# A decoder layer on one core: the MoE routers' logits computed with the router columns stationary, in four column groups

### What is the reference?

```python
x = x + cross_attend(rmsnorm(x, norm_mem), mem_k, mem_v, w_mem_q, w_mem_o)
xt = rmsnorm(x, norm_ffn)                    # (T, 1024)
lg = xt @ w_rg + b_rg                        # (T, 4)   groups
le = xt @ w_re + b_re                        # (T, 16)  experts
gid = argmax(lg); top-2 of the 4 experts of that group; softmax weights
# then sorting of the token-expert pairs into blocks of 128 rows, and the expert products
```

### What does the change do?

The router weights are held in 32 columns (20 used, the rest zero) and are the stationary operand. Piece k goes to the column group k % 4, so that the group sums of one tile stand on partitions 0-19, 32-51, 64-83 and 96-115 of a PSUM bank. VectorE copies them to `lq`; one product with `fold`, a matrix of zeros and ones, adds the four groups and turns the result back to rows by columns.

```diff
+    NQ = 32
+    QG = P // NQ
+        lq = g.sb("o_logits_by_group", [P, P], ctx=ctx)
+        fold = g.sb("o_fold", [P, NR], ctx=ctx)
-        wr = g.sb("o_w", [P, DK, NR], ctx=ctx)
+        wr = g.sb("o_w", [P, DK, NQ], ctx=ctx)
@@ sync: before the loads of wr
+            sp.wait_ge(s_wz, 1)
@@ tensor
             def logits(t):
                 copied(pe, t)
+                if t:
+                    pe.wait_ge(s_lq, t)
                 for k in range(DK):
-                    mm = nc.tensor.matmul(ps[:, LG, t * NR:(t + 1) * NR], hT[:, t % 2, k, :], wr[:, k, :],
-                                          start=(k == 0), stop=(k == DK - 1))
-                mm.then_inc(s_lt, 1)
+                    i = k % QG
+                    mm = nc.tensor.matmul(ps[i * NQ:(i + 1) * NQ, PR, 0:P], wr[:, k, :], hT[:, t % 2, k, :],
+                                          start=(k < QG), stop=(k >= DK - QG))
+                mm.then_inc(s_lg, 1)
+
+            def folded(t):
+                if t == 0:
+                    pe.wait_ge(s_fold, 1)
+                pe.wait_ge(s_lq, t + 1)
+                nc.tensor.matmul(ps[:, LG, t * NR:(t + 1) * NR], lq[:], fold[:], start=True, stop=True).then_inc(s_lt, 1)
...
             for c in range(NT):
                 product(1, c)
                 if c >= 2:
                     turn(c - 2)
+                if c >= 4:
+                    folded(c - 4)
                 if c >= 3:
                     logits(c - 3)
             turn(NT - 2)
+            folded(NT - 4)
             logits(NT - 3)
             turn(NT - 1)
+            folded(NT - 3)
             logits(NT - 2)
+            folded(NT - 2)
             logits(NT - 1)
+            folded(NT - 1)
@@ scalar and vector, turned(t)
                 if t >= 2:
-                    act.wait_ge(s_lt, t - 1)
+                    act.wait_ge(s_lg, t - 1)
@@ vector
+            def group_logits(t):
+                dve.wait_ge(s_lg, t + 1)
+                if t:
+                    dve.wait_ge(s_lt, t)
+                nc.vector.tensor_copy(lq[:], ps[:, PR, 0:P]).then_inc(s_lq, 1)
...
+            nc.vector.memset(wr[:, :, NR:NQ], 0.0).then_inc(s_wz, 1)
+            for i in range(QG):
+                op = nc.vector.tensor_copy(fold[i * NQ:(i + 1) * NQ, :], g.ident[i * NQ:(i + 1) * NQ, i * NQ:i * NQ + NR])
+            op.then_inc(s_fold, 1)
...
                 add(1, t)
                 if t >= 2 and t % 2:
                     turned(t - 2)
                 normed(t)
+                if t >= 4:
+                    group_logits(t - 4)
+            group_logits(NT - 4)
             turned(NT - 2)
+            for t in range(NT - 3, NT):
+                group_logits(t)
             dve.wait_ge(s_lt, NT)
```

More of the change, by code:

```diff
@@ L2624, in stage_o_router @@
         ss = g.sb("o_ss", [P, NT], ctx=ctx)
-        wr = g.sb("o_w", [P, DK, NR], ctx=ctx)
+        lq = g.sb("o_logits_by_group", [P, P], ctx=ctx)
+        fold = g.sb("o_fold", [P, NR], ctx=ctx)
+        s_wz, s_fold, s_lg, s_lq = (g.sem("o_" + n) for n in ("w_zeroed", "fold_ready", "group_logits", "group_logits_read"))
+        wr = g.sb("o_w", [P, DK, NQ], ctx=ctx)
         rb = g.sb("o_bias", [P, NR], ctx=ctx)
@@ L2867, in turned @@
                 if t >= 2:
-                    dve.wait_ge(s_lt, t - 1)
+                    dve.wait_ge(s_lg, t - 1)
                 nc.vector.tensor_copy(hT[:, t % 2].rearrange("p k t -> p (k t)"),
```

### What did one profiled run look like?

How to read it: one execution, slowest core, us unless ns; L and a number is a source line. 1 busy time by engine, 2 the same in 40 slices (tenths; PEclk the granted TensorE clock), 3 DMA queues, 4 the chain that set the end, 5 groups by cost and what they waited for, 6 DMA issues and landing times. The chain is left out here.

```text
span 2262.2 us, 31015 instructions
## 1 busy us (share of the span) xinstructions
PE 2032.5 (90%) x11366; PEld 1763.2 (78%) x11367; DVE 1022.6 (45%) x1108; ACT 777.6 (34%) x1098; POOL 359.1 (16%) x496
## 2 busy tenths in 40 slices
PE   5999899997999999679996999889898599999991
PEld 4778799997888888449995789667687488877881
DVE  3213355543555655352323420435433555875662
ACT  3232122221343444340102221423321355775662
POOL 1000010010444444320100000000000011222112
PEclk9999999999999999789998999899997699999995
DMA  5211233332343332584336000544225376997885
GB/s 177 89 65 45 62 85 91 86 84 59 122 126 113 120 121 72 158 269 132 105 112 228 19 19 19 195 157 149 97 80 200 102 242 203 360 373 223 292 301 181
DMA packets 241894, 324.47 MB, mean 143 GB/s; under 512 B 14209, under 2 KB 159649, under 8 KB 241761
## 3 DMA queue, kind: packets, MB, share of 16 engines
q1 hardware_dynamic: 206756, 267.60, 35.4%
q0 software_dynamic: 6912, 25.17, 4.6%
q10 hardware_dynamic: 28144, 30.54, 3.8%
HBM read 250.45 MB, written 72.82 MB: 143 GB/s over the span
## 5 line engine op out<-in xcount | busy, mean ns | idle before, releaser
L322 PE MATMUL psum<-hT_high,t_w_high 128*128 128x352 f32 x576 | 188.0, 326 | 5.7 <-DVE t_w_low L918 5.7
L3200 ACT ACTIVATE e_w_high<-big 128x2048 fp32r<-128x2048 f32 x96 | 179.1, 1907 | 39.0 <-PEq L2616 26.3
L323 PE MATMUL psum<-hT_low,t_w_high 128*128 128x352 f32 x576 | 186.7, 324 | 0.0
L324 PE MATMUL psum<-hT_high,t_w_low 128*128 128x352 f32 x576 | 186.6, 324 | 0.0
L3284 DVE TENSOR_TENSOR e_w_low<-big,e_w_high 128x2048 fp32r<-128x2048 f32 x64 | 144.1, 2288 | 41.5 <-ACT e_w_high L3200 40.8
L3143 PE MATMUL psum<-e_w_high,e_xT_high 128*128 128x512 f32 x368 | 149.0, 405 | 7.6 <-DVE e_xT_low L3279 4.3
L3144 PE MATMUL psum<-e_w_low,e_xT_high 128*128 128x512 f32 x368 | 146.9, 399 | 0.0
L3145 PE MATMUL psum<-e_w_high,e_xT_low 128*128 128x512 f32 x368 | 146.5, 398 | 0.0
L322 PE MATMUL psum<-hT_high,s_w_high 128*128 128x352 f32 x384 | 131.7, 343 | 0.0
L323 PE MATMUL psum<-hT_low,s_w_high 128*128 128x352 f32 x384 | 124.2, 323 | 0.0
L324 PE MATMUL psum<-hT_high,s_w_low 128*128 128x352 f32 x384 | 124.2, 323 | 0.0
(11 more groups left out here) (481 smaller groups left out, 4798.5 us busy)
## 6 DMA issues: line engine op xcount, KB each, us to landing
big<-in_w_expert_gate SPq DMA_DIRECT2D x32, 1024.0 KB, 9.0
big<-in_w_expert_up SPq DMA_DIRECT2D x32, 1024.0 KB, 11.3
big<-in_w_expert_down SPq DMA_DIRECT2D x32, 1024.0 KB, 13.3
t_w<-in_w_in SPq DMA_DIRECT2D x24, 512.0 KB, 4.5
x_scr<-t_conv_out ACTq DMA_DIRECT2D x20, 512.0 KB, 4.3
gate_scr<-s_gate_tanh ACTq DMA_DIRECT2D x16, 528.0 KB, 3.3
m_gates<-gate_scr SPq DMA_DIRECT2D x16, 528.0 KB, 5.4
s_w<-in_w_gate SPq DMA_DIRECT2D x16, 512.0 KB, 4.1
```

The lines of the kernel that those rows point to most:

```text
L322: nc.tensor.matmul(out, ah, w_h, start=start, stop=False)
L323: nc.tensor.matmul(out, ah, w_l, start=False, stop=False)
L324: return nc.tensor.matmul(out, al, w_h, start=False, stop=stop)
L3200: return nc.scalar.activation(dst, src, ACT.Copy)
```

### What were the times without the change?

| what | value |
|---|---|
| median of 3 runs | 2267.14 us (2263.4 to 2268.39) |
| profiled execution, its own time | 2263.95 us |
| its span in the profile | 2262.2 us |
| TensorE busy | 2032.5 us, 90% of the span |
| VectorE busy | 1022.6 us, 45% |
| ScalarE busy | 777.6 us, 34% |
| granted TensorE clock, mean | 0.95 |
| last product of the projection to last logits | 1725.5 to 1742.0 us of the span |

### What was expected?

The prediction took TensorE, never idle in the output projection's second half, as the bound. Waiting 13, logits -1, tail +1.5 and clock +9 made about +22 us: 2288 us, range 2278 to 2301.

### Did it help?

New time over old: 1.0073, so slower.

The kernel took 2282.26 us (median of 4 runs, 2281.4 to 2285.29) against 2266.66 us for the kernel before in the same comparison. The ratio is 1.0073 with a 95% interval of 1.0055 to 1.009: slower by 15.6 us, or 12 to 20 us by the interval.

The account below looks back on a forecast made before the run.

Parts of the forecast that it names:

- The narrow products overlap: Output projection, second half: 16 logits passes in column groups overlap, 0.6 us instead of 1.86; with 0.25 fold, saves 1.0 a tile.
- The added wait: From the fifth tile, TensorE awaits VectorE's copy behind normalisation, released 5.1 us after the product; period 11.4 instead of 8.2 us.
- The clock falls in the pauses: TensorE's clock halves in most periods, in pauses of about 3.9 us, costing 2 to 4 us each: +9 us in all.
- The loop's sum: Projection's second half: 4 x 3.2 = 13 us of waiting, less 1.2 for the early tile, plus 9 for the clock.
- The tail: From the turn of tile 6 on, 16.4 us before: same wait, shorter logits, four copies and folds in a row, about +1.5.
- The whole delay reaches the end: After the projection: the experts wait for the router's table, so the whole delay of about 22 us reaches the kernel's end.
- The way to a faster kernel that the prediction named: VectorE gets ahead, no pauses: 6 tiles gain 1.0 us, the tail about 2 more, 2259 us; chance of faster 0.04.

### Why was the prediction right, and where it missed?

The main cause of the slower kernel is the order of VectorE's instructions. The changed kernel computes a tile's logits in four column groups, VectorE copies the group sums, and a small product, the fold, adds them up. The fold and the next tile's logits on TensorE need VectorE's copy of the group sums of four tiles back. These sums had been ready since the period before, but VectorE issued the copy only behind the normalisation of the current tile, and that hangs on the current product through the addition, ScalarE's squares and GpSimd's scale. So TensorE stood idle for 3.7 us in each of five periods, and the granted clock fell from 2.4 to 1.2 GHz in each pause and stayed there for more than 5 us of work in the loop. With that one copy moved ahead of VectorE's addition for the current tile, and all else as in the changed kernel, the time was 2255.44 us instead of 2282.26, and 0.4% below the kernel before (interval 0.3 to 0.6%).

Point by point:

- **The narrow products overlap.** Forecast: 16 passes of 0.116 us (1.86 us a tile) become 0.6 us, judged from the attention's passes in four column groups. Measured: 0.64 us, and 0.30 us for the fold where it doesn't wait, forecast at 0.25. The forecast saving was 1.0 us a tile; without the wait the period was 7.32 us against 8.20, 0.9 us. By the Trainium skill, "TensorEngine Tiling (Array Packing)", section "Theoretical Speedup", an operand of at most 32 columns allows a speedup of up to four times. The 16 passes here went from 1.86 to 0.64 us, 2.9 times, which isn't a measure of that factor, as the passes before streamed 20 columns and these stream 128.
- **The added wait.** Forecast: TensorE is released about 5.1 us after the product and pauses 3.9 us. Measured: a release 4.8 us after the product's end (the start of the turn), and pauses of 3.72 to 3.81 us. The forecast period without any loss of clock was 11.4 us; with the pause filled by matmuls and the clock at 1.0 it was 11.31 us.
- **The clock falls in the pauses.** Forecast: a drop in most periods, +9 us in all, as an estimate from an idle stretch of the attention stage, where the clock fell after some 4 us of idleness. Measured: a drop in every one of the five pauses, already 2.2 to 2.5 us after TensorE had stopped. Filling the pause with work that nobody needs kept the clock at 1.0 and took the period from 13.7 to 11.31 us, so the clock cost 2.4 us a period, 9.6 us over four, and 1.7 us more in the tail (13.9 against 12.2 us). The kernel before, with TensorE made to wait for the normalisation (pauses of 3.52 us) and the old logits left alone, took 2294.57 us, and its clock fell in or shortly behind each pause as well, so the new products aren't needed for the fall. The Trainium skill, "TensorE: Matmul & The Clock Gate", section "HAM oscillation — how this bites in real kernels", describes this pattern, a loop whose every iteration waits long enough to be throttled anew; the trace agrees, with a granted clock of 1.00, 0.70 and 0.50 in three successive stretches of 2 us of the profile across a pause.
- **The loop's sum.** Forecast: +13 for waiting, +9 for the clock, -1.2 for the first tile's logits, together +20.8 us. Measured: four periods of 13.7 instead of 8.2 us, +22, less 1.2: the same 20.8 us. The split is close too: 12.4 us of waiting (four times 11.31 less 8.20 us) and 9.6 us of clock. That the clock's share came so close is in part luck, as it was put at 2 to 4 us for each drop.
- **The tail, the step that missed.** Forecast: "about +1.5" us, since the last tiles begin with the same wait, have shorter logits, and add four copies and folds in a row. Measured: 13.9 us where it had been 16.3, or -2.4. The term was mis-sized by 3.9 us; the forecast gave no number for what the shorter logits save there. Before, the three last tiles' logits ran at half clock at about 3.4 us each and filled the tail; after, they took 1.08, 0.64 and 0.64 us, and the clock was back at about 1758 us, 4 us ahead of the end. That saves 7.9 us on these three tiles, more than the wait of 3.7 us and the added folds and copies cost together.
- **The whole delay reaches the end.** Nearly: 18.6 us grew in the stage (+22 - 1.2 - 2.4 = 18.4), 17.5 us between the profiled spans and 15.6 us between the medians. The stretch behind the stage doesn't show a catching up: from the block table to the end it took 489.4 us before and 486.8 after, but also 487.1 us in the kernel with the copy moved ahead, where the table came earlier, and 488.7 us both with the wait put into the kernel before and with the pauses filled. The forecast's terms as given add up to 22.5 us, 2289.6 us on the 2267.14 us that it started from; it said about 22, and 2288. That stood 6 us above the measured time, 4 of which are the tail.

The way to a faster kernel that the prediction named, in which VectorE gets ahead and the pauses don't appear, was put at 2259 us. VectorE didn't get ahead by itself; it took the moved copy, and that gave 2255.44 us: four periods shorter by 0.88 us, 1.2 us for the first tile and a tail of 11.3 instead of 16.3 us (1721.01 to 1732.26), 9.7 us together against 9.8 us measured. The prediction had given the tail 2 us there, and it gained 5.

### What carries over to other kernels?

When a product's result must now go through another engine before TensorE can go on, look at where that engine's queue holds the new instruction: one whose inputs have been ready for a period must not stand behind one that hangs on the current period's product. Price such a pause twice, as waiting and as the half clock behind it; here 3.7 us of pause cost 2.4 us more, and a pause of 3.5 us put into the kernel before cost 1.7 us more. And judge a change of products only with the queue order mended: the same new products gave +15.6 us in one order and -9.8 us in the other.

### What did the runs show of the hardware that was not expected?

- 24 added matmuls in each of five pauses made the kernel faster, 2272.43 instead of 2282.26 us, with the pause's end left where it was and the clock kept up. In that kernel the last tiles too ran at full clock (all four remaining logits in 0.64 or 0.65 us).
- The clock didn't fall at the same point of a pause: in the changed kernel it fell during the pauses of 3.7 us, 2.2 to 2.5 us after TensorE had stopped. In the kernel before with a wait of 3.52 us put in it fell 1.6 to 1.9 us after TensorE had resumed in the four pauses inside the loop, with 1.7 instead of 2.4 us lost a period, and during the fifth pause, 2.1 us after the stop.
- In the kernel before, the clock fell in the tail at about 1730 us though the only pause there was 0.6 us: TensorE's work around it was turns and logits with 20 streamed columns. With the copy moved ahead it fell in the tail too, at about 1726 us, behind a pause of 1.6 us. So a long pause isn't the only thing in this stage behind which the clock falls. What in the tail's work let it fall was not tried.
